# Layer 2 behind the convolution without the split into two fp32r parts, as pairs of 64-column products, and two more places for weight chunks

## The edit

Every chunk of layer 2 behind the convolution goes through TensorE as fp32, not split. The activations of the core's 64 rows are the stationary side with 64 columns, and two products that belong to different blocks of the sum go to the lower and the upper half of the output partitions (`side`); the same `fold` adds the halves. The high and low copies of the activations, and the splits of 35 chunks on ScalarE and VectorE, go. The query of layer 2 is done for the core's 64 rows alone, in the same way. Two more places hold chunks for a time: one in place of `att` and the state of layer 0, one in the upper part of `v`.

```diff
-WHOLE = [FIRST["conv"]] + list(range(FIRST["conv"] + 3, FIRST["xq1"] + 2)) + [FIRST["out1"], FIRST["out1"] + 1, FIRST["gu1"] + 1, FIRST["down1"] + 3]
+WHOLE = [FIRST["conv"]] + list(range(FIRST["conv"] + 3, FIRST["xq1"] + 2)) + list(range(FIRST["out1"], NCH))
...
+ATT_SLOT, OWN_SLOT = RAW + 10, RAW + 11
...
+AT_ATT = FIRST["gu0"] + 4
+AT_OWN = FIRST["gu0"] + 6
...
-        while _slot == MIX_SLOT or _slot == VALUE_SLOT and _n > FIRST["out0"] + 1 or _slot in ROW_SLOTS and ROWS_END <= _n < AT_ROW0:
+        while _slot in (MIX_SLOT, ATT_SLOT) or _slot == OWN_SLOT and _n >= ROWS_END or _slot == VALUE_SLOT and _n > FIRST["out0"] + 1 or _slot in ROW_SLOTS and ROWS_END <= _n < AT_ROW0:
...
+                if n == AT_ATT:
+
+                    sp.wait_ge(o_acc, 1)
+                if n == AT_OWN:
+
+                    sp.wait_ge(o_acc, 1)
+                    sp.wait_ge(o_tr, 2)
...
-                if n == FIRST["gu0"] + 4:
+                if n == FIRST["gu0"] + 7:
                     # (bias_rows: waits, and the transfer)
...
-            def both(to, a, b, start, stop):
-
-                mm(to, a, b[0], start=start, stop=False)
-                return mm(to, a, b[1], start=False, stop=stop)
+            def side(bank, i):
+
+                return ps[i * OWN:(i + 1) * OWN, bank, :]
...
-            whole_rows(FIRST["xq1"], 0, 6)
+            def half_rows(n, c, bank, a):
+
+                pe.wait_ge(landed[SLOT[n]], 16 * HELD[n])
+                for kk in range(4):
+                    ins = mm(side(bank, kk % 2), a(4 * c + kk), whole(n, kk), start=(c == 0 and kk < 2), stop=(c == 1 and kk >= 2))
+                ins.then_inc(chunk_done, 1)
...
+            half_rows(FIRST["xq1"], 0, 6, own_rows1)
             unit_turn(3)
-            whole_rows(FIRST["xq1"] + 1, 1, 6)
+            half_rows(FIRST["xq1"] + 1, 1, 6, own_rows1)
...
-            for h in range(XH):
-                ins = nc.tensor.transpose(ps[:, 7, h * P:(h + 1) * P], halves[:, 0, h * P:(h + 1) * P], ident[:, :])
-            ins.then_inc(xq_tr, 1)
+            fold_turn(7, halves[:, 0, :]).then_inc(xq_tr, 1)
...
+            def half_pairs(n, k, a, first, last):
+
+                pe.wait_ge(landed[SLOT[n]], 16 * HELD[n])
+                for b in range(2):
+                    for kk in range(2):
+                        ins = mm(side(6 + b, kk), a(k + kk), whole(n, 2 * kk + b), start=first, stop=last)
                 ins.then_inc(chunk_done, 1)
...
-            attended(0)
-            attended(1)
-
+            for c in range(2):
+                half_pairs(FIRST["out1"] + c, 2 * c, lambda k: xo1[:, k, :], c == 0, False)
             for c in range(2, 6):
                 if c in (2, 4):
-                    pe.wait_ge(ln_lo, c // 2)
-                mixed(c)
+                    pe.wait_ge(ln_silu, c // 2)
+                half_pairs(FIRST["out1"] + c, 2 * OUT_ORDER[c], lambda k: yn[:, k, :], False, c == 5)
...
-                    n = FIRST["gu1"] + 2 * j + c
-                    if n in PLACE:
-                        half_width(n, c, j % 4, lambda k: hf1[:, k, :])
-                    else:
-                        half_unsplit(n, c, j % 4, lambda k: hf1[:, k, :].bitcast(F32))
+                    if j == 0:
+                        pe.wait_ge(n_gain, 2 * FFN1 + c + 1)
+                    half_rows(FIRST["gu1"] + 2 * j + c, c, j % 4, ffn_rows)
...
             for c in range(NB - 1):
-                pe.wait_ge(act_lo[1], c + 1)
-                if FIRST["down1"] + c in PLACE:
-                    pairs(FIRST["down1"] + c, c, 6, both, lambda k: act1[:, k, :], c == 0, False)
-                else:
-                    pair_unsplit(FIRST["down1"] + c, c, 6, lambda k: act1[:, k, :].bitcast(F32))
+                pe.wait_ge(h_done[1], c + 1)
+                half_pairs(FIRST["down1"] + c, 2 * c, lambda k: act1[:, k, :], c == 0, False)
```

More of the change, by code:

```diff
@@ L76 @@
 MIX_SLOT, ROW_SLOTS, MEM_SLOTS, REST_SLOT, BIAS_SLOT, KEY_SLOT, NSLOT = (
-    RAW, (RAW + 1, RAW + 2, RAW + 3), (RAW + 4, RAW + 5), RAW + 6, RAW + 7, RAW + 8, RAW + 10)
+    RAW, (RAW + 1, RAW + 2, RAW + 3), (RAW + 4, RAW + 5), RAW + 6, RAW + 7, RAW + 8, RAW + 12)
 VALUE_SLOT = RAW + 9
+ATT_SLOT, OWN_SLOT = RAW + 10, RAW + 11
 AT_VALUE = FIRST["xq0"]
@@ L90 @@
 ADDED = {AT_VALUE: VALUE_SLOT, AT_STATE: MIX_SLOT, AT_STATE + 1: ROW_SLOTS[0], AT_STATE + 2: ROW_SLOTS[1], AT_OUT: ROW_SLOTS[2],
[L91 removed]
+         AT_ATT: ATT_SLOT, AT_OWN: OWN_SLOT, AT_REST: REST_SLOT, AT_ROW0: ROW_SLOTS[0], AT_BIAS: BIAS_SLOT, AT_MEM: MEM_SLOTS[0], AT_MEM + 1: MEM_SLOTS[1],
          AT_ROW2: ROW_SLOTS[2], AT_ROW1: ROW_SLOTS[1], AT_KEY: KEY_SLOT}
@@ L230, in build @@
         hfL = place("hfL", [P, KT, P], F32R, at=at_sig + 4 * KB)
-        silu0 = place("silu0", [P, 2, 256], at=at_f)
-        hid0 = place("hid0", [P, 2, 256], at=at_f + 2 * KB)
+        silu0 = place("silu0", [P, 2, 256], at=at_hn + 13 * KB)
+        hid0 = place("hid0", [P, 2, 256], at=at_hn + 15 * KB)
         fin_row = place("fin_row", [P, D], at=at_hn + 16 * KB)
@@ L235, in build @@
         actH = place("actH", [P, 2 * NB, P], F32R, at=at_hn)
-        actL = place("actL", [P, 2 * NB, P], F32R, at=at_hn + 11 * KB)
+        actL = place("actL", [P, 2 * NB, P], F32R, at=at_hn + 17 * KB)
         hn1 = place("hn1", [P, KT, P], at=at_hn)
@@ L256, in build @@
         raw_slots, lo_slots = [raw[:, i, :] for i in range(RAW)], [wL[:, i, :] for i in range(RAW)]
-        for i, at in enumerate((at_mix, at_v - 4 * KB, at_v + 4 * KB, at_k, at_memH, at_memL, at_mix + 6 * KB, at_bias, at_keys, at_xg)):
+        for i, at in enumerate((at_mix, at_v - 4 * KB, at_v + 4 * KB, at_k, at_memH, at_memL, at_mix + 6 * KB, at_bias, at_keys, at_xg, at_h1,
+                                 at_v + 12 * KB)):
             assert at + 8 * KB <= nc.sbuf_usable_end
@@ L263, in build @@
         halves = place("halves", [P, 2, BLK], at=at_f)
[L264 to L267, removed]
+        xo1 = place("xo1", [P, XH, OWN], at=at_mix + 4 * KB)
+        act1 = place("act1", [P, 2 * NB, OWN], at=at_hn)
         silu1 = place("silu1", [P, 2, P], at=at_hn + 26 * KB)
-        hid1 = place("hid1", [P, 2, P], at=at_hn + 27 * KB)
         res = place("res", [P, D], at=at_hn + 12 * KB)
@@ L292, in build @@
         kv_k, kv_v = sem("kv_k"), sem("kv_v")
-        xo_blank, s_rcp = sem("xo_blank"), sem("s_rcp")
+        s_rcp = sem("s_rcp")
         s_acc, s_max, s_exp, s_norm, pt_tr, pt_copy, xo_acc, xo_hi, xo_lo = (sem(n) for n in (
@@ L298, in build @@
         x_new = sem("x_new")
-        h_silu, h_done, act_tr, act_hi, act_lo = [[sem(f"{n}{layer}") for layer in range(2)] for n in (
-            "h_silu", "h_done", "act_tr", "act_hi", "act_lo")]
+        h_silu, h_done = [[sem(f"{n}{layer}") for layer in range(2)] for n in ("h_silu", "h_done")]
+        act_tr, act_hi, act_lo = sem("act_tr"), sem("act_hi"), sem("act_lo")
         c_glu, c_sig, c_u, c_tr, c_ub, c_prod_pool, c_prod_dve, c_prod_act, c_sum, c_done = (sem("c_" + n) for n in (
             "glu", "sig", "u", "tr", "ub", "prod_pool", "prod_dve", "prod_act", "sum", "done"))
-        ln_sum, ln_cent, ln_sq, ln_part, ln_scaled, ln_var, ln_ms, ln_root, ln_norm, ln_silu, ln_hi, ln_lo = (sem("ln_" + n) for n in (
-            "sum", "cent", "sq", "part", "scaled", "var", "ms", "root", "norm", "silu", "hi", "lo"))
+        ln_sum, ln_cent, ln_sq, ln_part, ln_scaled, ln_var, ln_ms, ln_root, ln_norm, ln_silu = (sem("ln_" + n) for n in (
+            "sum", "cent", "sq", "part", "scaled", "var", "ms", "root", "norm", "silu"))
         r_out, r_out_dve, r_fold, r_gu, r_gu_fold, r_root, r_root_copy = (sem(n) for n in (
             "r_out", "r_out_dve", "r_fold", "r_gu", "r_gu_fold", "r_root", "r_root_copy"))
+        q_root, q_root_copy = sem("q_root"), sem("q_root_copy")
         dw_turned = sem("dw_turned")
@@ L322, in build @@
         SS, MS, RT, MAXI, NEG, ESUM, ERCP, OSS, OMS, ORT, LB, TOP = 0, 10, 20, 30, 34, 38, 42, 46, 54, 62, 70, 94
-        LBV, OML, ZERO, RT2, PSS, ONE, SPARE, INV_D = 102, 110, 118, 119, 120, 124, 125, 159
+        LBV, OML, ZERO, RT2, PSS, ONE, SPARE, RT1, INV_D = 102, 110, 118, 119, 120, 124, 125, 158, 159
         SCORES = (4, 6)
@@ L367, in normed @@
                 return memH[:, ks, m], memL[:, ks, m]
-            if u == FFN0:
-                return hfH[:, ks, :], hfL[:, ks, :]
-            return hf1[:, ks, 0:OWN], hf1[:, ks, OWN:P]
+            return hfH[:, ks, :], hfL[:, ks, :]
         def turned(g):
@@ L469, in _ @@
                 if n == FIRST["down1"]:
-                    sp.wait_ge(ln_lo, 2)
+                    sp.wait_ge(chunk_done, FIRST["out1"] + 6)
                     sp.dma_start(fin_parts[:, :], rows_in[0:1, 4 * D:5 * D].rearrange("a (k n) -> (a k) n", k=KT)).then_inc(in_fin, 16)
@@ L716, in hidden_hi @@
             def hidden_hi(j):
-                act.wait_ge(act_tr[0], j + 1)
+                act.wait_ge(act_tr, j + 1)
```

(102 more changed lines are left out.)

2 lines of the change are left out of this document (removed).

## The computation

```python
# layer 1: D_MODEL 1024, X_WIDTH 512, FFN_HIDDEN 2816, 512 tokens, 256 memory rows
hn = rmsnorm(x, norm_mix_g[layer])
proj = hn @ b_w_in[j] + b_b_in[j]
m_out = conv_mixer(proj[..., :-X_WIDTH], ...)      # GLU, depthwise conv of 31 taps, LayerNorm, silu
xq = proj[..., -X_WIDTH:]
kv = mem_n @ xattn_w_kv[layer]
x_out = cross_attn(xq, kv[..., :X_WIDTH], kv[..., X_WIDTH:])
x = x + jnp.concatenate([m_out, x_out], axis=-1) @ w_out[layer]
hn = rmsnorm(x, norm_ffn_g[layer])
gu = hn @ ffn_w_gu[layer]
x = x + (jax.nn.silu(gu[..., :FFN_HIDDEN]) * gu[..., FFN_HIDDEN:]) @ ffn_w_down[layer]
return rmsnorm(x, final_norm_g)
```

## Baseline

| what | value |
|---|---|
| device time, three runs | 501.85, 504.16 and 510.98 us, median 504.16 |
| span of the profiled execution, slowest core (core 1) | 481.8 us |
| spans of the eight cores | 477.4 to 481.8 us |
| TensorE busy | 464.7 us, 96% |
| VectorE busy | 368.9 us, 77% |
| ScalarE busy | 319.6 us, 66% |
| transfers | 125.68 MB, mean 261 GB/s |
| GB/s in the slices from 169 to 217 us (12 us each) | 87, 176, 263, 324 |

### Profiler output for the unedited kernel

How to read it: one execution, slowest core, us unless ns; L and a number is a source line. 1 busy time by engine, 2 the same in 40 slices (tenths; PEclk the granted TensorE clock), 3 DMA queues, 4 the chain that set the end, 5 groups by cost and what they waited for, 6 DMA issues and landing times.

```text
span 481.8 us, 6880 instructions; the slowest of 8 cores (477.4 to 481.8 us)
## 1 busy us (share of the span) xinstructions
PE 464.7 (96%) x2274; PEld 367.9 (76%) x2274; DVE 368.9 (77%) x370; ACT 319.6 (66%) x416; POOL 22.9 (5%) x36
## 2 busy tenths in 40 slices
PE   6899999999999999999999999999999999999994
PEld 6388888888899899988788888876458557877772
DVE  2479875755585687877899998766787977999983
ACT  3636358632434447838987777756997878998952
POOL 0004500000000000000000000000240000000001
PEclk9899999999999999999999999999999999999998
DMA  7999169520079852489999999999999999999911
GB/s 211 320 325 326 56 187 313 199 88 0 1 234 307 333 176 87 176 263 324 347 326 333 345 335 343 338 341 337 339 333 336 333 345 335 333 338 344 353 51 22
DMA packets 17827, 125.68 MB, mean 261 GB/s; under 512 B 1976, under 2 KB 2112, under 8 KB 2944
## 3 DMA queue, kind: packets, MB, share of 16 engines
q1 hardware_dynamic: 17792, 125.24, 78.0%
HBM read 124.97 MB, written 0.26 MB: 260 GB/s over the span
## 4 chain that ended last, share of the span: by engine, by line
PE 78%; issue 7%; ACT 7%; DVE 4%; DMA 3%; SPq 0%; DVEq 0%; ACTq 0%
PE ps L1340 17%; PE ps L1342 16%; PE ps L1341 16%; PE ps L1674 6%; ACT wH L547 4%; DMA raw<-weights 3%; PE ps L1346 3%; PE ps L1513 3%; PE ps L1347 2%; PE ps L1769 2%; PE ps L1360 1%; PE ps L1411 1%; PE ps L1469 1%; PE ps L1415 1%; PE ps L1421 1%
## 5 line engine op out<-in xcount | busy, mean ns | idle before, releaser
L907 DVE TENSOR_TENSOR wL<-raw,wH 128x2048 fp32r<-128x2048 f32 x68 | 154.9, 2291 | 16.2 <-ACT wH L547 10.6
L547 ACT ACTIVATE wH<-raw 128x2048 fp32r<-128x2048 f32 x68 | 129.7, 1917 | 19.7 <-PE ps L1342 12.0
L907 DVE TENSOR_TENSOR lo_more<-raw_more,wH 128x2048 fp32r<-128x2048 f32 x34 | 77.7, 2291 | 7.0 <-ACT wH L547 6.9
L547 ACT ACTIVATE wH<-raw_more 128x2048 fp32r<-128x2048 f32 x34 | 64.8, 1914 | 3.7 <-PE ps L1342 2.4
L1340 PE MATMUL ps<-wH,hfH 128*128 128x512 f32 x88 | 35.4, 402 | 0.3 <-DVE lo_more L907 0.3
L1346 PE MATMUL ps<-wH,hf 128*128 128x512 f32 x84 | 34.4, 409 | 1.0 <-DVE hf L939 0.3
L1341 PE MATMUL ps<-wH,hfL 128*128 128x512 f32 x88 | 34.4, 391 | 0.0
L1340 PE MATMUL ps<-wH,hnH 128*128 128x512 f32 x72 | 28.9, 401 | 0.1
L1341 PE MATMUL ps<-wH,hnL 128*128 128x512 f32 x72 | 28.0, 389 | 0.0
L1340 PE MATMUL ps<-hnH,wH 128*128 128x512 f32 x64 | 25.6, 400 | 0.0
L1342 PE MATMUL ps<-hnL,wH 128*128 128x512 f32 x64 | 25.0, 391 | 0.0
(11 more groups left out here) (307 smaller groups left out, 1023.5 us busy)
## 6 DMA issues: line engine op xcount, KB each, us to landing
raw<-weights SPq DMA_DIRECT2D x78, 1024.0 KB, 16.6
raw_more<-weights SPq DMA_DIRECT2D x36, 1024.0 KB, 16.9
bias_rows<-rows SPq DMA_DIRECT2D x2, 1024.0 KB, 15.0
xrow<-xw SPq DMA_DIRECT2D x3, 512.0 KB, 14.7
mrow<-mem SPq DMA_DIRECT2D x1, 1024.0 KB, 25.9
x<-xw SPq DMA_DIRECT2D x1, 512.0 KB, 4.8
out<-res SPq DMA_DIRECT2D x1, 256.0 KB, 3.0
cst_sb<-cst SPq DMA_DIRECT2D x1, 182.5 KB, 5.9
```

Source lines behind the costliest of these rows:

```text
L547: A(wH[:, i % HI, :], raw_slots[SLOT[n]], ACT.Copy).then_inc(hi_ready, 1)
L907: V.tensor_tensor(lo_slots[SLOT[n]], raw_slots[SLOT[n]], wH[:, i % HI, :].bitcast(F32), ALU.subtract).then_inc(lo_ready, 1)
```

## Forecast, written ahead of the run

TensorE and the transfers were both taken as full in layer 2, with TensorE's products ending last. Savings of about 6, 4, 2 and 1 us sum to 13 us, with transfers ending nearly together with TensorE: 491 us, range 483 to 504.

## Timing with the edit

Run time went up by 1.3%.

The changed kernel took 508.33 us (median of five, 507.97 to 509.75), the kernel before on the same chip 501.85 us (five, 501.29 to 510.98). The ratio is 1.0128, 95% interval 1.0107 to 1.0149: slower by 1.3%, where 491 us was forecast. A stretch is, from here on, a time of 10 us or more in which one core's granted clock stands at 0.81 of the full one.

The account below looks back on a forecast made before the run.

Parts of the forecast that it names:

- The sum: TensorE's savings in layer 2: about 6 us in the last two products, 4, perhaps 2 and 1, together 13 us.
- two products of 64 columns run together: Layer 2 chunks: two products in different column halves overlap, so a chunk takes about 1.7 us instead of 3.4.
- The terms of TensorE: Layer 2 savings on TensorE: last two products 6 us, output product 4, query 2, normed rows' split 1.
- The output product: Layer 2's output product, 16.4 us before: six chunks at 1.7 plus some wait give about 12, 4 us less.
- gate, up and down with their folds: 33 chunks of layer 2's last two products: 2 x 1.7 for those unsplit plus 31 x 0.1, about 6 us saved.
- the missing split of the normed rows: Layer 2: the normed rows need no split any more, saving perhaps 1 us.
- The query: Query chunks of layer 2, before the output product: perhaps 2 us saved.
- the transfers end up to 6 us earlier: Two more places put up to two chunks in the queue's idle time, 192.4 to 203.8 us; last lands earlier.
- The rival that was named: Pairs don't run together: 3.4 us a chunk, 33 chunks lengthen by about 50 us, some 550; slower by over 2%: 0.13.
- partial overlap: Pairs in layer 2 overlap only partly, 2 us a chunk, which would leave about 498 us; no chance of its own given.

## Afterwards

### Why the prediction was wrong

The main cause of the measured outcome is TensorE's granted clock, which cost the changed kernel more than the change gains; where neither kernel loses clock for long, the change is a gain of 6.4 us (481.5 to 475.2 us). In each of the five executions that were timed, the slowest core had a mean clock of 0.889 to 0.893, as with about half of its time at 0.81 of the full clock; in the one trace this is two stretches at 0.81, from 72 to 230 us, in products that the change leaves as they were, and from 400 us to near the end, in layer 2, and that core took 506.4 us. Core 0 of the same execution had none and took 467.4 us, 10.6 us less than core 0 of the kernel before. The core with two stretches thus ended 39 us after the one without. The kernel before took 501.9 us in the same measurement; in later runs it took 481.5 us without a stretch and 500 to 505 us with one, so its time fits one, though the clock of those executions wasn't measured.

What failed, step by step:

- The sum was taken off the measured 504 us as if the 20 us between the trace's span (481.8 us) and the timed runs were fixed. This is the step that made the forecast wrong. Those 20 us weren't a cost of the timing: in every execution whose cores were listed, the device time is 1.5 to 1.7 us above the longest span. They are the size of one stretch at 0.81, which the trace of the kernel before didn't contain; the changed kernel had two on its slowest core, and the second one cost more than the change gains. As an estimate, of the 17 us between forecast and measurement some 13 belong to the second stretch (508.3 us against 495.4, the median with one stretch on another chip) and 6.6 to a gain of 6.4 instead of 13 us; the kernel before, 2.3 us faster in the second measurement, takes a part back. With no stretch in either kernel the change takes 474.1 to 475.2 us against 480.0 to 482.1 us on one chip, ratio 0.986 (0.984 to 0.988), and with one stretch 493.3 to 496.2 us against 500.2 to 504.6 us on another.
- Why the slowest core had a second stretch is not settled. For the 64-column products on real data as its cause: in the traces a stretch began in layer 2 only where they ran on data (10 of 40 cores in five traces, none of 24 with split products, none of 24 with the feed-forward's rows set to zero); but the count is small, and the traces without such products on data hold no long stretch anywhere, so where the long ones of those kernels began isn't known. Against it: with each of these products issued twice, a long stretch came on 7 of 24 pairs of neighbouring cores, with the kernel before on that chip on 8 of 28; and in the traces from two more chips no core had one in layer 2. The two added places aren't ruled out either: with them alone three of ten executions took 525 to 545 us, against one of thirteen of the kernel before, but on three other chips the kernels that had them beside the 64-column products met stretches not clearly more often (five of seven executions against eleven of eleven, four of six against five of seven, two of six against three of eleven). The chip's part is large: on one chip the kernel before had a stretch in eleven of eleven executions, on another in two of thirteen.
- That two products of 64 columns run together was right: 1.78 us a chunk, against 3.4 us of an unsplit one and 1.8 of a split one. The Trainium skill, "TensorE: Matmul & The Clock Gate", Part 3 (packing small matmuls), gives three column tiles of 32 columns a speed-up of 2.38; the trace agrees in kind, with 1.9 times for two of 64.
- The terms of TensorE were nearly right on a core at full clock: 13 us were summed, 10.6 measured. The output product gave 4.3 us (14.9 to 10.6; 4 forecast, from 16.4 us on core 1, where the clock had fallen to half for a part of it, 0.90 in the mean), gate, up and down with their folds 5.2 us (79.9 to 74.7; 6 forecast), the missing split of the normed rows between the two 0.4 (1 forecast). The query was mis-sized: 2 us forecast, 0.6 measured at the start of the output product, as its shorter products are now followed by a wait of 2.07 us for ScalarE's copy of the query rows, which still stands behind convolution work.
- On five of eight cores, in each of two later traces of the changed kernel, the clock falls to half, the 1.2 GHz level, behind that wait, for 3.4 or 6.8 us (0.50 from 354.4 to 361.2 us on one core), and there the output product starts 2.7 us later than on a core without the fall (372.85 against 370.12 us). The kernel before has no such fall there, and one of 3.4 us on two of its eight cores at 370 to 376 us. The fall isn't the whole: one core without it, whose clock was low near the start instead (0.54 from 8 to 15.4 us), ended at 472.8 us, while others without it ended at 467.6 and 469.7. The slowest core keeps a gain of 6.4 us, not 13 (481.5 to 475.2 us where neither kernel had a stretch).
- That the transfers end up to 6 us earlier failed. The two places do take three more chunks before the bias rows, which puts the transfers about 6.6 us ahead on core 0 (DMA share 1.01 and 1.00 in the slices from 190 to 210 us; 0.56 and 0.79 before). But nearly 4 us of that is given back at 310 to 330 us, where the queue waits for the next places to come free (275 GB/s; 338 before), more in later pauses, and at the end the transfers are about 1 us ahead (share from 450 to 460 us 0.40; 0.52 before), and the last chunk is waited for. Placed alone in the kernel before, the two places changed nothing where neither had a stretch (ratio 0.9991, 0.9978 to 1.0005); the 64-column products without them took 475.55 us, with them 475.16.
- The rival that was named, 64-column products that don't run side by side, at 550 us, didn't come. The lower clock wasn't among the ways to the other side. The 498 us named for a partial overlap, 2 us a chunk, doesn't follow from the other terms: 33 chunks at 0.3 us more each give about 501.

### What to carry to other kernels

Before a sum is taken off a measured time, compare that time with the span of the profile, and core with core: here 20 us of 502 lay in no row of the trace, and a second loss of that kind outweighed the gain. A kernel that is timed on all eight cores should be compared again on a second chip before a difference of one per cent is put down to an edit. When products are halved, look at what then ends last: here a copy behind convolution work and the last two landings took what the products gave.

### What was not expected of the hardware

- The stretches at 0.81 of the clock come to two neighbouring cores together (2 and 3 from 16 to 176 us, 4 and 5 from 72 to 230 us), last about 160 us in these two cases, and end while TensorE stays busy (165.93 of the next 170 us on core 5). A core with one ends some 20 to 22 us later (489.7 against 467.4 us in this trace, one early stretch; 499 against 478 us in the kernel before, at a mean clock of 0.94). The Trainium skill, "TensorE: Matmul & The Clock Gate", Part 1, describes a peak-current limit that takes a whole die to 13/16 (0.81) of the clock and holds it while the load lasts; the ratio agrees, but cores 0 and 1 stayed at 1.00 beside cores 2 and 3 of their die, and the stretches ended under load, so here the measurement decides.
- The Trainium skill, "TensorE: Matmul & The Clock Gate", Part 1, also says that zero operands don't call that limit. With the rows of one feed-forward set to zero the long stretches stayed (three of six executions had one), but most of the kernel still ran on data; no run here shows what all zeros would do.
- How often a stretch comes differs from chip to chip more than from kernel to kernel: two of 13, three of 11, five of seven and eleven of 11 executions of one and the same kernel, the one before.
